# Weight chunks of 256 columns instead of 128, with two extra staging slots in a borrowed buffer

**Profiler page.** The page is one execution under the profiler, slowest core; times in us unless marked ns, Lnnn a source line. Parts: engine busy times, 40 slices in busy tenths (PEclk is TensorE's granted clock), DMA queues, the critical chain, the costliest instruction groups (busy, mean ns, idle before and its releaser), DMA issues.

```text
span 1564.6 us, 19031 instructions; the slowest of 8 cores (1545.8 to 1564.6 us)
## 1 busy us (share of the span) xinstructions
PE 1021.4 (65%) x5760; PEld 568.7 (36%) x5760; DVE 636.4 (41%) x1042; ACT 278.8 (18%) x577; POOL 498.3 (32%) x589
## 2 busy tenths in 40 slices
PE   1136767646888794666756698877456544587787
PEld 0125424413544441333522454433223421343343
DVE  0013565555433221393735533312283654532322
ACT  0003222103111111222112111111222221211111
POOL 1112443234433312343323533312343202532311
PEclk9998877578999997788577799998788556798999
DMA  9997163000699925547000299952947240099951
GB/s 174 150 158 95 14 61 35 1 1 0 54 116 129 128 60 135 94 41 68 1 0 1 24 114 127 128 82 74 182 41 68 64 131 14 0 97 108 124 77 54
DMA packets 241940, 118.28 MB, mean 76 GB/s; under 512 B 189729, under 2 KB 225697, under 8 KB 241842
## 3 DMA queue, kind: packets, MB, share of 16 engines
q0 software_dynamic: 218544, 89.67, 51.3%
q1 hardware_dynamic: 23298, 27.40, 5.4%
HBM read 192.81 MB, written 13.89 MB: 132 GB/s over the span
## 4 chain that ended last, share of the span: by engine, by line
PE 43%; DMA 21%; DVE 13%; issue 11%; POOL 7%; ACT 3%; DVEq 1%; POOLq 0%; ACTq 0%; SPq 0%
PE ps L543 18%; PE ps L972 10%; DMA wring<-w_gate 6%; DMA arena<-w_ada 6%; DMA wring<-w_up 3%; PE ps L814 2%; POOL aT L505 2%; PE ps L785 2%; PE ps L588 2%; PE ps L770 2%; PE ps L390 2%; DVE arena L622 2%; POOL xres L915 2%; DMA warena<-w_down 1%; DVE warena L842 1%
## 5 line engine op out<-in xcount | busy, mean ns | idle before, releaser
L543 PE MATMUL ps<-aT,wring 128*128 128x512 bf16 (+2 forms) x2880 | 495.7, 331 | 133.8 <-DMA wring<-w_gate 35.7
L543 PEld LDWEIGHTS ps<-aT,wring 128*128 128x128 bf16 x2880 | 265.9, 101 | 363.9 <-issue 207.6
L972 PE MATMUL ps<-warena,arena 128*128 128x512 bf16 x748 | 165.3, 384 | 16.5 <-DMA warena<-w_down 16.0
L956 DVE SCALAR_TENSOR_TENSOR ftmp<-ftmp,ps 128x512 f32<-128x512 f32 (+2 forms) x132 | 70.3, 533 | 223.0 <-ACT ftmp L954 221.7
L527 POOL DMA_DIRECT2D wring<-w_gate x66 | 58.6, 888 | 253.4 <-PE ps L543 253.4
L483 PE MATMUL ps<-ident,xsr 128*128 128x128 f32 x272 | 55.0, 376 | 126.3 <-DVE xsr L472 126.3
L954 ACT ACTIVATE ftmp<-ps 128x512 f32<-128x512 f32 (+2 forms) x132 | 62.4, 472 | 396.8 <-PE ps L543 373.8
L972 PEld LDWEIGHTS ps<-warena,arena 128*128 128x128 bf16 x748 | 73.7, 99 | 107.1 <-issue 21.6
L483 PEld LDWEIGHTS ps<-ident,xsr 128*128 128x128 f32 x272 | 46.8, 199 | 135.6 <-issue 135.6
L962 DVE SCALAR_TENSOR_TENSOR arena<-ftmp,ps 128x512 bf16<-128x512 f32 (+2 forms) x132 | 70.3, 533 | 46.9 <-PE ps L543 34.9
L900 ACT ACTIVATE junk<-ps 128x512 bf16<-128x512 f32 x68 | 40.6, 597 | 243.8 <-PE ps L972 161.2
(11 more groups left out here) (161 smaller groups left out, 1305.0 us busy)
## 6 DMA issues: line engine op xcount, KB each, us to landing
warena<-w_down POOLq DMA_DIRECT2D x66, 256.0 KB, 8.6
wring<-w_gate POOLq DMA_DIRECT2D x66, 256.0 KB, 6.3
wring<-w_up POOLq DMA_DIRECT2D x66, 256.0 KB, 7.6
arena<-w_ada POOLq DMA_DIRECT2D x12, 1024.0 KB, 11.9
wring<-w_in POOLq DMA_DIRECT2D x48, 256.0 KB, 4.9
xres<-xp SPq DMA_DIRECT2D x16, 512.0 KB, 14.8
yp<-xres SPq DMA_DIRECT2D x16, 512.0 KB, 2.6
warena<-w_out POOLq DMA_DIRECT2D x3, 2048.0 KB, 33.4
```

The costliest lines, as they stand in the source:

```text
L543: S.op("pe", lambda e, kc=kc: e.matmul(ps[bank][:, 0:n], lhsT=wring[:, r, kc, :], rhs=aT[:, kc, c0:c0 + n], start=(kc == 0), stop=(kc == 7 ...
L956: S.op("dve", lambda e, bg=bg, k=k, n=n: e.scalar_tensor_tensor(out=ftmp2[:, k, 0:n], in0=ftmp[:, k, 0:n], scalar=1.0, in1=ps[bg][:, 0:n], ...
L972: S.op("pe", lambda e, j=j, li=li, half=half, bank=banks[half]: e.matmul(ps[bank][:, :], lhsT=actT(j, li * 128, 128), rhs=wd_sb(j)[:, half ...
```

**Old kernel.**

| | before |
|---|---|
| time, median of 2 (lowest to highest) | 1570.94 us (1568.79 to 1573.1) |
| the profiled execution: its time, its span | 1566.39 us, 1564.6 us |
| spans of the eight cores | 1545.8 to 1564.6 us |
| busy: PE, PEld, DVE, ACT, POOL | 65%, 36%, 41%, 18%, 32% |
| software DMA queue: packets, MB, share of 16 engines | 218544, 89.67, 51.3% |
| packets under 512 B, of all | 189729 of 241940 |
| chain that ended last: PE L543; DMA of w_gate, w_up, w_down | 18%; 6%, 3%, 1% |
| L527, issue of a load into wring: count, mean | 180, about 890 ns |
| idle of PE ahead of L972 (w_down matmuls) until w_down landed | 16.0 us |

**Task.**

```python
h = rmsnorm(x, norm_pre_mix) * (1.0 + sc1) + sh1
z = h @ w_in
zq, zf, zi, zg, zu, zv = jnp.split(z, [...], axis=-1)
oa, s_new = hgrn2_mixer(zq, zf, zi, zg, lb, gnorm_w, s0)
ob, v_rows = chunk_mlp_mixer(zu, zv, ln_v_g, ln_v_b, w_spatial, b_spatial)
m = jnp.concatenate([oa, ob], axis=-1) @ w_out
x = x + g1 * rmsnorm(m, norm_post_mix)
h2 = rmsnorm(x, norm_pre_ffn) * (1.0 + sc2) + sh2
f = (jax.nn.silu(h2 @ w_gate) * (h2 @ w_up)) @ w_down
x = x + g2 * rmsnorm(f, norm_post_ffn)
```

**Change tried.** A chunk now has 256 columns (8 x 128 x 256), so its rows are 512 B in bfloat16 where they were 256 B, and there are 90 loads instead of 180. The memory of `wring` makes two slots of that size, and the two halves of `xsr` are two more, which a chunk may take only in stretches marked by `xsr_ok`: the mixer projections after the first `pre_norm` (not u in the last pass) and the FFN after the second. Elsewhere only two slots are open. A load takes the free slot whose last chunk is oldest; when there is none, the issue stops and is tried again later. A chunk serves two values of h or j, and is given free after the second.

```diff
@@ -508,41 +508,66 @@
                         reads=[b_ft[k], b_mod], writes=[b_aT[li]])
 
         WQ = []
+        WQ_tag = []
         for _p in range(3):
-            for h in range(4):
-                WQ += [(win_v, h * 128), (win_v, 512 + h * 128)]
-            WQ += [(win_v, 1536 + h * 128) for h in range(4)]
-            WQ += [(win_v, 2048 + h * 128) for h in range(4)]
-            for j in range(NJ):
-                WQ += [(wg_v, j * 128), (wu_v, j * 128)]
+            for hp in range(2):
+                WQ += [(win_v, hp * 256), (win_v, 512 + hp * 256)]
+            WQ += [(win_v, 1536 + hp * 256) for hp in range(2)]
+            WQ += [(win_v, 2048 + hp * 256) for hp in range(2)]
+            WQ_tag += [(_p, "B")] * 6 + [(_p, "B") if _p < 2 else (_p, "U")] * 2
+            for jp in range(NJ // 2):
+                WQ += [(wg_v, jp * 256), (wu_v, jp * 256)]
+            WQ_tag += [(_p, "F")] * NJ
+        xsr_ok = set()
         wq_pos = [0]
         wq_issued = [0]
+        wq_restrict = [True]
+        wq_rr = [0]
+        wring_flat = wring[:].rearrange("p a k n -> p (a k n)")
+        wslot = [wring_flat[:, 0:2048], wring_flat[:, 2048:4096], xsr[:, 0, :].bitcast(BF16), xsr[:, 1, :].bitcast(BF16)]
+        wslot_r = [b_wring[0], b_wring[1], b_xsr[0], b_xsr[1]]
+        wslot_w = [[b_wring[0]], [b_wring[1]], [b_xsr[0], b_s0[0], b_snew[0]], [b_xsr[1], b_s0[1], b_snew[1]]]
+        slot_owner = [None] * 4
+        chunk_slot = {}
+        consumed = set()
 
         def wq_issue(upto):
             while wq_issued[0] <= min(upto, len(WQ) - 1):
+                cands = [0, 1, 2, 3] if WQ_tag[wq_issued[0]] in xsr_ok else [0, 1]
+                free = [sl for sl in cands if slot_owner[sl] is None or slot_owner[sl] in consumed]
+                if not free:
+                    return
+                free.sort(key=lambda sl: -1 if slot_owner[sl] is None else slot_owner[sl])
+                sl = free[0]
                 k = wq_issued[0]
                 wq_issued[0] += 1
+                slot_owner[sl] = k
+                chunk_slot[k] = sl
                 src_v, col0 = WQ[k]
-                r = k % 4
-                S.dma("pool", lambda e, r=r, src_v=src_v, col0=col0: e.dma_start(out=wring[:, r], in_=src_v[:, :, col0:col0 + 128]),
-                      writes=[b_wring[r]])
+                S.dma("pool", lambda e, sl=sl, src_v=src_v, col0=col0: e.dma_start(out=wslot[sl].rearrange("p (k n) -> p k n", k=8),
+                                                                                  in_=src_v[:, :, col0:col0 + 256]),
+                      writes=wslot_w[sl])
 
         def wring_load(src_v, col0):
             k = wq_pos[0]
             wq_pos[0] += 1
             assert WQ[k][1] == col0 and WQ[k][0] is src_v, (k, col0)
             wq_issue(k)
-            return k % 4
+            assert k in chunk_slot, "weight chunk could not be issued (no free staging slot)"
+            return k
 
         def wq_done():
+            for k in range(wq_pos[0]):
+                consumed.add(k)
             wq_issue(wq_pos[0] - 1 + 4)
 
-        def fm_matmul(r, grp, bank):
+        def fm_matmul(k, sub, grp, bank):
             c0, n, tl, _s = grp
+            sl = chunk_slot[k]
             for kc in range(8):
-                S.op("pe", lambda e, kc=kc: e.matmul(ps[bank][:, 0:n], lhsT=wring[:, r, kc, :], rhs=aT[:, kc, c0:c0 + n],
-                                                    start=(kc == 0), stop=(kc == 7)),
-                     reads=[b_wring[r]] + [b_aT[t] for t in tl], writes=[b_ps[bank]], signal=(kc == 7))
+                S.op("pe", lambda e, kc=kc: e.matmul(ps[bank][:, 0:n], lhsT=wslot[sl][:, kc * 256 + sub * 128:kc * 256 + (sub + 1) * 128],
+                                                    rhs=aT[:, kc, c0:c0 + n], start=(kc == 0), stop=(kc == 7)),
+                     reads=[wslot_r[sl]] + [b_aT[t] for t in tl], writes=[b_ps[bank]], signal=(kc == 7))
 
         PASS_TILES = [6, 6, 5]
         for pas in range(3):
@@ -573,6 +598,8 @@
                 wd_load(j, b_ada if pas == 0 else [])
             wq_issue(wq_pos[0] + 3)
             pre_norm(tiles, sflags, Gpre, 0)
+            xsr_ok.add((pas, "B"))
+            wq_issue(wq_pos[0] + 3)
 
             first_mix = [True]
 
@@ -593,18 +620,19 @@
 
             S.op("pool", lambda e: e.memset(vout[:], 0.0), writes=[b_vout])
             for h in range(4):
-                rq = wring_load(win_v, h * 128)
-                rf = wring_load(win_v, 512 + h * 128)
+                if h % 2 == 0:
+                    rq = wring_load(win_v, (h // 2) * 256)
+                    rf = wring_load(win_v, 512 + (h // 2) * 256)
                 for gi, grp in enumerate(groups):
                     c0, n, tl, is_s = grp
                     bq = next_bank()
-                    fm_matmul(rq, grp, bq)
+                    fm_matmul(rq, h % 2, grp, bq)
                     zi_ = rot("zq")
                     S.op("act", lambda e, bq=bq, zi_=zi_, n=n: e.activation(out=zq[zi_][:, 0:n], in_=ps[bq][:, 0:n], func=AF.Copy),
                          reads=[b_ps[bq]], writes=[b_zq[zi_]])
                     bf_ = next_bank()
-                    fm_matmul(rf, grp, bf_)
-                    if gi == len(groups) - 1:
+                    fm_matmul(rf, h % 2, grp, bf_)
+                    if gi == len(groups) - 1 and h % 2 == 1:
                         wq_done()
                     ti = rot("th")
                     S.op("act", lambda e, bf_=bf_, ti=ti, n=n: e.activation(out=thb[ti][:, 0:n], in_=ps[bf_][:, 0:n], func=AF.Tanh, scale=0.5),
@@ -635,12 +663,13 @@
                          reads=[b_kb[ti], b_Pi[ti]], writes=[b_kd[h]])
 
             for h in range(4):
-                rg = wring_load(win_v, 1536 + h * 128)
+                if h % 2 == 0:
+                    rg = wring_load(win_v, 1536 + (h // 2) * 256)
                 for gi, grp in enumerate(groups):
                     c0, n, tl, is_s = grp
                     bg = next_bank()
-                    fm_matmul(rg, grp, bg)
-                    if gi == len(groups) - 1:
+                    fm_matmul(rg, h % 2, grp, bg)
+                    if gi == len(groups) - 1 and h % 2 == 1:
                         wq_done()
                     ti = rot("th")
                     S.op("act", lambda e, bg=bg, ti=ti, n=n: e.activation(out=thb[ti][:, 0:n], in_=ps[bg][:, 0:n], func=AF.Tanh, scale=0.5),
@@ -794,12 +823,13 @@
 
 
             for h in range(4):
-                ru = wring_load(win_v, 2048 + h * 128)
+                if h % 2 == 0:
+                    ru = wring_load(win_v, 2048 + (h // 2) * 256)
                 for gi, grp in enumerate(groups):
                     c0, n, tl, is_s = grp
                     bu = next_bank()
-                    fm_matmul(ru, grp, bu)
-                    if gi == len(groups) - 1:
+                    fm_matmul(ru, h % 2, grp, bu)
+                    if gi == len(groups) - 1 and h % 2 == 1:
                         wq_done()
                     S.op("act", lambda e, bu=bu, n=n, h=h, c0=c0: e.activation(out=uu[:, h * TB + c0:h * TB + c0 + n], in_=ps[bu][:, 0:n],
                                                                               func=AF.Gelu_apprx_tanh), reads=[b_ps[bu]], writes=[b_uu] + wd_tail + b_ada)
@@ -932,22 +962,26 @@
                 S.dma("sp", lambda e: e.dma_start(out=d_oa, in_=oaT[:]), reads=b_oa, final=True)
                 S.dma("sp", lambda e: e.dma_start(out=d_ob, in_=aT[:, 4:8, :]), reads=b_aT, final=True)
             pre_norm(tiles, sflags, Gpf, 24)
+            xsr_ok.add((pas, "F"))
+            wq_issue(wq_pos[0] + 3)
...
 
             first_act = [True]
             for j in range(NJ):
-                rg = wring_load(wg_v, j * 128)
-                ru = wring_load(wu_v, j * 128)
+                if j % 2 == 0:
+                    rg = wring_load(wg_v, (j // 2) * 256)
+                    ru = wring_load(wu_v, (j // 2) * 256)
                 for gi, grp in enumerate(groups):
                     c0, n, tl, is_s = grp
                     bg = 2 + (mmring[0] % 2) * 2
                     mmring[0] += 1
                     bu = bg + 1
-                    fm_matmul(rg, grp, bg)
-                    fm_matmul(ru, grp, bu)
+                    fm_matmul(rg, j % 2, grp, bg)
+                    fm_matmul(ru, j % 2, grp, bu)
                     if gi == len(groups) - 1:
-                        wq_done()
+                        if j % 2 == 1:
+                            wq_done()
                         if j >= 4:
                             wd_load(j, ([b_wzv, b_wo, b_uu] + b_vln + b_ada) if j == 4 else [])
                     k = rot("ft")
```

**Estimate beforehand.** The prediction took the FFN stages as bound by the DMA engines, through their number of packets. Savings of 16 + 13 + 22, or 51 us, reduced to 47, gave 1524 us, range 1500 to 1554.

**After the run.** New time over old: 0.9649, so faster.

The kernel after took 1507.7 us (median of 11 runs), that of before 1565.83 us (10 runs): a ratio of 0.9649, 95% interval 0.9612 to 0.9685, so 3.5% faster. Now and then a die runs slower, at a lower granted clock; ratios, and times set against each other, leave such runs out and so can lie a few us under the medians given as measured. The profiled execution has a span of 1508.4 us (slowest core; the cores lie between 1485.3 and 1508.4), against 1564.6 us.

The account below looks back on a forecast made before the run.

Parts of the forecast that it names:

- Where the time would go: Three FFN stages: 51 us less, reduced to 47; nothing counted for the mixer projections or GpSimd's halved issue time.
- The DMA engines are full, at shares of 1.04 to 1.09: FFN stage of each pass: bound by the DMA engines, and within them by the number of packets.
- The price of a packet: FFN stages: 256 B packets take about 43 ns, 512 B about 68; DMA work falls 16%, bound about 120 us.
- TensorE's own bound: FFN stages: matmuls alone make 119 us in each of the first two passes, 103 us in the last.
- The sum: FFN stages of about 122, 121 and 120 us: 16 + 13 + 22, or 51 us less, reduced to 47.
- The cut: FFN stages: saving reduced from 51 to 47 us, as chunks freed only after two steps load in larger bursts.
- The way to the other side: FFN stages: bytes bind, paired chunks land late; 13.5 us a pair, 148 a stage, 1600 in all; chance of slower 0.04.

**Why the forecast time held, and the reason only in part.**

The main cause of the 3.5% is that TensorE waits less for gate and up chunks in the three FFN stages: it sat idle for their landing for 47.1 us before and 15.5 us after. Two parts of the change bring that about, and both were measured on one chip, where the kernel before took 1546.3 us. Chunks are asked for earlier, since the borrowed buffer doubles the staging: eight slots of the old 128-column chunks, with nothing else changed, took 1508.3 us, a ratio of 0.9747 (0.9681 to 0.9812), and six slots, on another chip, 0.9828 (0.9807 to 0.9849). And rows of 512 B instead of 256 B take less DMA time for the same bytes: in the new staging, with twice the loads a chunk in both, they brought the time from 1526.4 to 1494.2 us. How the 52 us divide depends on which part is put in first. Eight narrow slots released every step are worth 38, and the wider chunks then 14. Staging released in pairs, as the new kernel has it, is worth 20, and the larger packets then 32.

The 56 us of the profile add up so. The waits for landings shrank by 31.6 us. Waits for VectorE and ScalarE between the matmuls shrank by 10.5 (14.2 to 3.7); that these follow from late chunks is likely, not shown. TensorE's busy time shrank by 13.9 (350.8 to 336.9), 7.5 of them in the last stage, where the granted clock was 0.90 before and 0.94 after (0.93 and 0.97 on another chip). There a wait costs twice: in the kernel before, TensorE sat idle from 1410 to 1412 us for a gate chunk, the granted clock was 0.50 (1.2 GHz) from 1412 to 1416 us, and the 24 matmuls behind the landing took 7.03 us (first line). The same 24 behind a landing in the run with eight slots, at full clock, took 4.07 (second line):

```profile
1412.40 7.03 PE ps L543 x24
1398.66 4.07 PE ps L566 x24
```

- **Where the time would go: right.** The prediction named the three FFN stages alone, and counted nothing for the mixer or GpSimd's issue work. The stages shrank by 56.1 us (411.8 to 355.7) of a 56.2 us difference in span. With 512 B packets but the old number of loads the ratio was the same, 0.9647.
- **"The DMA engines are full, at shares of 1.04 to 1.09": wrong.** This is the step that failed. With the same packets of 256 B the share rose to 1.23 to 1.29 and the rate from 108-115 to 125-128 GB/s, by four more slots. The time that packets take in sum hardly moves: over the first FFN stage 106.9% of 16 engines for 138 us, or 2,360 engine-us, before, and 123.0% for 118 us, or 2,322, with eight slots. The same work was done in less time, so the engines had room before. What bounded the stage was a loop: slot released, load issued, landed 7 to 10 us after the release, with one step (5.2 us) of matmuls to cover it. The first stage took 137.5 us, 12.5 on average for each of eleven pairs of steps, where the matmuls alone take 10.4 us a pair, 114 us in all.
- **The price of a packet: near, but it acts another way.** The prediction had the DMA work of a stage fall by 16%, from 2,428 to 2,050 engine-us, and the bound of the stage with it. The work fell by 21% (97.1% of 16 engines for 120 us is 1,864, against 2,360). It shortened the stage because loads land sooner. In the same staging, with loads of 256 KB in the first FFN stage, gate and up chunks landed after 6.3 to 8.0 us with rows of 512 B and after 7.3 to 10.5 us with rows of 256 B, and that was worth 32 us. The Trainium skill, "DMA: Bandwidth & Descriptors", section "Specifications", puts the smallest transfer for line rate at 512 B. The runs agree in direction, by the rows as they are written. They do not show 256 B as a rate of its own: it went from 110 to 127 GB/s with the loads in flight.
- **TensorE's own bound: 119 us forecast, about 114 found.** The prediction scaled 24 matmuls in 4.50 us, 16 wide and 8 narrow ones, by columns to 5.4 us a step. A full pair of steps takes 10.40 us, 5.2 a step, or 114 us for a stage; with each wide chunk fetched by two loads two stages took 116.1 and 115.1 us.
- **The sum, and some luck.** Stages of 122, 121 and 120 us were forecast, and 120.2, 118.7 and 116.8 measured. The saving of 51 us, cut to 47 for the later release of a chunk, was 56 in the profile. The cut was too small: with 256 B packets, release in pairs and not every step cost 18 us (1526.4 against 1508.3, on the same chip, and with as many bytes of staging). The bound of TensorE was too high, and the gain of the staging itself, 20 to 38 us, stood in no term. These errors offset each other. The stages came near the forecast because the matmuls' own time is a floor close under it, whichever cause removes the waits, so the number does not confirm the reason.
- **The way to the other side** was that bytes and not packets bind, so that a pair freed at once lands later than it is needed, for 1600 us in all. The first half did not hold: the same bytes took 21% less engine time. (Its 13.5 us a pair does not follow from its parts either, as two landings of 7 us are 14 before w_down is added.) Late landing is real where staging is short: with the wider chunks alone, and no borrowed slots, the kernel took 1783 us, 237 more than before, with the landing of each pair bare. The four slots of 256 columns are what avoids it, and even so TensorE still waits for up chunks: 8.4 us in the last stage, at most 2.8 us at a time.

One thing stays open: against eight slots of narrow chunks, the whole change was compared only by ratios from different chips, and these come close at their intervals' ends (0.9681 to 0.9812 against 0.9612 to 0.9685).

**What to carry to other kernels.**

Before calling a stream of loads bound by bandwidth, set the time from release of a buffer to landing against the compute between release and use. Here the first was longer, 7 to 10 us against 5.2, and two more buffers helped although the DMA share read over 100%. Wider pieces in the same memory lengthen that loop and must be paid for with more memory, which a buffer idle in that stage can lend. Try the parts apart, since here the deeper staging alone gave 2.5%, the wider chunks alone lost 15%, and both together gave 3.5%.

**What the runs showed of the hardware.**

The DMA share over 16 engines is no gauge with an end at 100%. With about the same packets in the first FFN stage (44,400 to 45,800, of 256 B but for w_down) it read 107% with four slots for loads of 256 KB, 118% with six and 123% with eight (129% in the last pass), and the rate went 110 to 112, 123, 127 GB/s; the three are from different chips. With eight slots the last stage, whose steps are shorter, moved 128 GB/s, hardly more than the 127 of the first, but its gate and up chunks landed after 15 to 18 us instead of 11 to 13; with four slots they had landed there after 6 to 8. In the same last stage packets of 512 B went at 138 GB/s, and the stage took 110.1 us instead of 116.2. Whether 138 is an end was not tried.

The granted clock fell to 0.50 around waits of TensorE for a load, and behind one such wait 24 matmuls took 7.03 us that took 4.07 behind another, at full clock.
